# Two heads per instruction in a stick-breaking attention stage

**Profiler page.** How to read it: one execution, slowest core, us unless ns; L and a number is a source line. 1 busy time by engine, 2 the same in 40 slices (tenths; PEclk the granted TensorE clock), 3 DMA queues, 4 the chain that set the end, 5 groups by cost and what they waited for, 6 DMA issues and landing times.

```text
span 2384.9 us, 28293 instructions
## 1 busy us (share of the span) xinstructions
PE 2263.8 (95%) x10366; PEld 1787.7 (75%) x10366; DVE 960.4 (40%) x1433; ACT 842.1 (35%) x1410; POOL 975.8 (41%) x435
## 2 busy tenths in 40 slices
PE   8999999997899899999998999999998879999997
PEld 6888887874446688888785888888877548888886
DVE  3112347356773511234764321134523663211345
ACT  4222235324763422223523322222333663322222
POOL 4444444551002644444452354444344323544442
PEclk9999999998989999999998999999999889999999
DMA  4222232430001222223231132322232002332221
GB/s 182 96 97 93 101 110 88 134 114 32 1 1 54 88 88 106 88 106 106 79 116 54 71 123 88 106 88 103 74 106 71 1 1 71 106 106 88 106 88 71
DMA packets 29801, 202.67 MB, mean 85 GB/s; under 512 B 3360, under 2 KB 4000, under 8 KB 6048
## 3 DMA queue, kind: packets, MB, share of 16 engines
q1 hardware_dynamic: 28800, 198.55, 23.7%
q10 hardware_dynamic: 928, 3.14, 0.4%
HBM read 198.54 MB, written 2.10 MB: 84 GB/s over the span
## 4 chain that ended last, share of the span: by engine, by line
PE 85%; DVE 7%; ACT 4%; issue 3%; POOL 1%; DMA 1%; SPq 0%; ACTq 0%; DVEq 0%; POOLq 0%
PE PS L888 26%; PE PS L889 26%; PE PS L890 26%; DVE ACC L1348 1%; PE PS L1197 1%; PE PS L1290 1%; PE PS L1166 1%; DVE NMAX L1562 1%; PE PS L1278 1%; DVE TMP L1428 1%; PE PS L1125 1%; POOL X L445 1%; PE PS L957 1%; DMA RAW<-wstream 1%; ACT PT L687 1%
## 5 line engine op out<-in xcount | busy, mean ns | idle before, releaser
L420 POOL TENSOR_TENSOR WL<-RAW,WH 128x1024 fp32r<-128x1024 f32 x368 | 909.4, 2475 | 1296.6 <-ACT WH L486 1296.6
L888 PE MATMUL PS<-XH,WH 128*128 128x512 f32 (+1 forms) x2200 | 863.4, 392 | 29.3 <-DVE XL L1340 21.9
L890 PE MATMUL PS<-XH,WL 128*128 128x512 f32 (+1 forms) x2200 | 852.6, 388 | 0.0
L889 PE MATMUL PS<-XL,WH 128*128 128x512 f32 (+1 forms) x2200 | 852.5, 388 | 0.0
L486 ACT ACTIVATE WH<-RAW 128x1024 fp32r<-128x1024 f32 x368 | 388.6, 1060 | 1275.3 <-PE PS L890 1231.3
L888 PEld LDWEIGHTS PS<-XH,WH 128*128 128x128 f32 x2200 | 415.3, 189 | 123.9 <-POOL WL L420 19.0
L889 PEld LDWEIGHTS PS<-XL,WH 128*128 128x128 f32 x2200 | 415.6, 189 | 86.4 <-issue 4.1
L890 PEld LDWEIGHTS PS<-XH,WL 128*128 128x128 f32 x2200 | 415.1, 189 | 84.5
L888 PE MATMUL PS<-HH,WH 128*128 128x512 f32 x672 | 261.4, 389 | 0.0
L889 PE MATMUL PS<-HL,WH 128*128 128x512 f32 x672 | 261.4, 389 | 0.0
L890 PE MATMUL PS<-HH,WL 128*128 128x512 f32 x672 | 261.4, 389 | 0.0
(11 more groups left out here) (193 smaller groups left out, 1632.9 us busy)
## 6 DMA issues: line engine op xcount, KB each, us to landing
RAW<-wstream SPq DMA_DIRECT2D x183, 1024.0 KB, 4.8
X<-xT SPq DMA_DIRECT2D x4, 512.0 KB, 9.0
WORK<-memT ACTq DMA_DIRECT2D x2, 1024.0 KB, 5.8
outT<-WORK SPq DMA_DIRECT2D x8, 256.0 KB, 2.1
RAW<-wstream SPq DMA_DIRECT2D x2, 512.0 KB, 5.8
PB<-WORK ACTq DMA_DIRECT2D x8, 127.8 KB, 2.3
CST<-consts SPq DMA_DIRECT2D x1, 912.0 KB, 11.8
WORK<-constsb SPq DMA_DIRECT2D x1, 256.0 KB, 13.0
```

Of the source, the lines that this page charges most:

```text
L420: pool.tensor_tensor(WL[:, s, :, :].rearrange("p a b -> p (a b)"), RAW[:, s, :], WH[:, s, :, :].rearrange("p a b -> p (a b)").bitcast(F), ...
L888: pe.matmul(o, wh, xh, start=start, stop=False)
L889: pe.matmul(o, wh, xl, start=False, stop=False)
L890: return pe.matmul(o, wl, xh, start=False, stop=stop)
```

**Old kernel.**

| | us |
|---|---|
| Median of three runs (2386.8 to 2389.04) | 2387.18 |
| The profiled execution | 2386.68 |
| Its span | 2384.9 |
| TensorE matmul busy in the span | 2263.8 |
| DVE busy | 960.4 |
| ScalarE busy | 842.1 |
| POOL busy | 975.8 |

**Reference program.**

```python
for blk in range(s_len // BLOCK_Q):          # blocks of 128 queries
    z = jnp.einsum("bhtd,bhsd->bhts", qb, kb) * scale
    causal = s_idx < t_idx
    log_not = jnp.where(causal, jax.nn.log_sigmoid(-z), 0.0)
    tail = lax.cumsum(log_not, axis=3, reverse=True) - log_not
    log_a = jax.nn.log_sigmoid(z) + tail
    a = jnp.where(causal, jnp.exp(log_a), 0.0)
    outs.append(jnp.einsum("bhts,bhsd->bhtd", a, vb))
```

**Change tried.** A pair (two heads of a chunk, one key block) takes the place of a step. Clip, Exp, Ln, maximum, rounding, subtraction and weights are one instruction for both heads, with a tile of two banks or slots. The strict mask is added to the scores on TensorE ahead of the clip, and the product with the mask on DVE goes. The parts XH and XL of a pair are put at other columns of the slots in odd chunks, and a rounding waits for tails of an earlier chunk only. The lags are 2 and 3 pairs in place of 4 and 6 steps. The number of tail matmuls stays.

```diff
-LAG_T = 4
-LAG_V = 6
-SBANKS = 6
+LAG_T = 2
+LAG_V = 3
...
+        LT = sb("LT", [P, 2, S])
...
-        ASLOT = [PB[:, 2, :], PB[:, 3, :], W[:, 20, :], W[:, 21, :]]
-        ESLOT = [PT[:, 0, :], PT[:, 1, :], TMP[:, 0, :], TMP[:, 1, :]]
+        ASLOT = [PB[:, 2:4, :], W[:, 20:22, :]]
+        ESLOT = [PT[:, 0:2, :], TMP[:, 0:2, :]]
+
+        LSLOT = [PB[:, 0:2, :], LT[:, :, :]]
+
+        def sb_cols(p, width):
+
+            at = (p // 4 % 2) * (P, 2 * P, 0, 0)[p % 4]
+            return slice(at, at + width)
+
+        def sb_bank(p):
+            return slice(2 * (p % 3), 2 * (p % 3) + 2)
+
+        def sb_x(p):
+            return slice(2 * (p % 4), 2 * (p % 4) + 2)
...
-        SBSTEPS = [(2 * c + r, j) for c in range(6) for j in range(NT - 1, -1, -1) for r in range(2)]
+        SBPAIRS = [(c, j) for c in range(6) for j in range(NT - 1, -1, -1)]
...
-                for t, (h, j) in enumerate(SBSTEPS):
+                for p, (c, j) in enumerate(SBPAIRS):
                     w = S - j * P
-                    pool.wait_ge(sb_hi, t + 1)
-                    pool.tensor_tensor(XL[:, t % 8, 0:w], PB[:, t % 2, 0:w], XH[:, t % 8, 0:w].bitcast(F),
+                    pool.wait_ge(sb_hi, p + 1)
+                    pool.tensor_tensor(XL[:, sb_x(p), sb_cols(p, w)], LSLOT[p % 2][:, :, 0:w],
+                                       XH[:, sb_x(p), sb_cols(p, w)].bitcast(F),
                                        ALU.subtract).then_inc(sb_lo, 1)
...
+            def sb_exp_ln(p):
+
+                e = ESLOT[p % 2][:, :, 0:S - SBPAIRS[p][1] * P]
+                act.wait_ge(sb_clip, p + 1)
                 act.activation(e, e, ACT.Exp).then_inc(sb_exp, 1)
-                act.wait_ge(sb_exp, t + 1)
+                act.wait_ge(sb_exp, p + 1)
                 act.activation(e, e, ACT.Ln, bias=1.0).then_inc(sb_ln, 1)
 
-            def sb_round(t):
-
-                w = S - SBSTEPS[t][1] * P
-                act.wait_ge(sb_l, t + 1)
-                if t >= 8:
-                    act.wait_ge(sb_tri, t - 1)
-                act.activation(XH[:, t % 8, 0:w], PB[:, t % 2, 0:w], ACT.Copy).then_inc(sb_hi, 1)
...
+            def sb_round(p):
+
+                w = S - SBPAIRS[p][1] * P
+                act.wait_ge(sb_l, p + 1)
+                c = p // 4 - (p % 4 < 2)
+                if c > 0:
+                    act.wait_ge(sb_tri, 8 * c)
+                act.activation(XH[:, sb_x(p), sb_cols(p, w)], LSLOT[p % 2][:, :, 0:w], ACT.Copy).then_inc(sb_hi, 1)
+
+            def sb_weights(p):
+                w = S - SBPAIRS[p][1] * P
+                act.wait_ge(sb_tri, 2 * p + 2)
+                if p >= 2:
+                    act.wait_ge(sb_pv, 2 * p - 2)
+                act.activation(ASLOT[p % 2][:, :, 0:w], PS[:, sb_bank(p), 0:w], ACT.Exp).then_inc(sb_a, 1)
+
+            for p in range(n + LAG_T):
+                if p >= LAG_T:
+                    sb_weights(p - LAG_T)
+                if p < n:
+                    sb_exp_ln(p)
+                if 1 <= p <= n:
+                    sb_round(p - 1)
...
+            def sb_scores(p):
+                c, j = SBPAIRS[p]
+                if p >= 3:
+                    pe.wait_ge(sb_a, p - 2)
+                for r in range(2):
+                    f = slice(DH * r, DH * r + DH)
+                    pe.matmul(PS[:, 2 * (p % 3) + r, 0:S - j * P], W[f, 8 + c, j * P:(j + 1) * P],
+                              Q[f, c, j * P:S], start=True, stop=False, skip_group_check=True)
+                for r in range(2):
+                    pe.matmul(PS[:, 2 * (p % 3) + r, 0:P], IDB, CSB[:, B_STRICT:B_STRICT + P], start=False,
+                              stop=False, skip_group_check=True).then_inc(sb_qk, 1)
+
+            def sb_tail(p):
+
+                c, j = SBPAIRS[p]
                 w = S - j * P
...
+                pe.wait_ge(sb_lo, p + 1)
+                for r in range(2):
+                    bank = PS[:, 2 * (p % 3) + r, :]
+                    for n in range(NT - j):
+                        col, width, m = n * P, w - n * P, SUMS[:, 1 if n == 0 else 0, :]
+                        for part in (XH, XL):
+                            mm = pe.matmul(bank[:, col:w], m, part[:, 2 * ((p - n) % 4) + r, sb_cols(p - n, width)], start=False,
+                                           stop=n == NT - j - 1 and part is XL, skip_group_check=True)
+                    mm.then_inc(sb_tri, 1)
...
+            for p in range(n + LAG_V):
+                if p < n:
+                    sb_scores(p)
+                if 0 <= p - LAG_T < n:
+                    sb_tail(p - LAG_T)
+                if p >= LAG_V:
+                    sb_values(p - LAG_V)
...
-                chain(dve.tensor_tensor(lt[:, 0:w], ESLOT[t % 4][:, 0:w], PS[:, t % SBANKS, 0:w], ALU.max))
-                dve.tensor_tensor(lt[:, 0:P], lt[:, 0:P], CST[:, K_MASK:K_MASK + P], ALU.mult).then_inc(sb_l, 1)
...
+                lt = LSLOT[p % 2]
+                dve.tensor_tensor(lt[:, :, 0:w], ESLOT[p % 2][:, :, 0:w], PS[:, sb_bank(p), 0:w],
+                                  ALU.max).then_inc(sb_l, 1)
+
+            for p in range(n + LAG_V + 2):
+                if p < n:
+                    sb_clip_(p)
+                if 1 <= p <= n:
+                    sb_soft(p - 1)
```

More of the change, by code:

```diff
@@ L838, in _ @@
             project("projB")
[L839 to L843, removed]
+            n = len(SBPAIRS)
+            def sb_exp_ln(p):
+                e = ESLOT[p % 2][:, :, 0:S - SBPAIRS[p][1] * P]
+                act.wait_ge(sb_clip, p + 1)
                 act.activation(e, e, ACT.Exp).then_inc(sb_exp, 1)
-                act.wait_ge(sb_exp, t + 1)
+                act.wait_ge(sb_exp, p + 1)
@@ L1269, in _ @@
             pe.wait_ge(turned, FLIPS[max(FLIPS)]["c"])
[L1271 to L1283, removed]
-                w = S - j * P
[L1285 to L1293, removed]
@@ L1295, in sb_values @@
-            def sb_values(t):
-                h, j = SBSTEPS[t]
-                c = h // 2
+            n = len(SBPAIRS)
+            def sb_scores(p):
[9 more added lines that the diff above has]
+                              stop=False, skip_group_check=True).then_inc(sb_qk, 1)
@@ L1298, in sb_values @@
+            def sb_values(p):
+                c, j = SBPAIRS[p]
                 w = S - j * P
-                pe.wait_ge(sb_a, t + 1)
-                if h % 2 == 0 and j == NT - 1 and c >= 2:
+                pe.wait_ge(sb_a, p + 1)
+                if j == NT - 1 and c >= 2:
                     pe.wait_ge(sb_o, c - 1)
-                r = slice(DH * (h % 2), DH * (h % 2) + DH)
-                pe.matmul(PS[r, 6 + c % 2, j * P:S], V_SB[:, j, h * DH:(h + 1) * DH], ASLOT[t % 4][:, 0:w],
-                          start=j == NT - 1, stop=j == 0, skip_group_check=True).then_inc(sb_pv, 1)
@@ L1306, in _ @@
-            pe.wait_ge(sums_ready, 1)
[L1307 to L1317, removed]
+                for r in range(2):
+                    f, h = slice(DH * r, DH * r + DH), 2 * c + r
+                    pe.matmul(PS[f, 6 + c % 2, j * P:S], V_SB[:, j, h * DH:(h + 1) * DH],
+                              ASLOT[p % 2][:, r, 0:w], start=j == NT - 1, stop=j == 0,
+                              skip_group_check=True).then_inc(sb_pv, 1)
@@ L1678, in _ @@
             project("projB", "kv")
-            n = len(SBSTEPS)
+            n = len(SBPAIRS)
             def sb_take(c):
@@ L1683, in sb_take, with sb_clip_, sb_soft @@
                 dve.tensor_copy(W[:, c, :], PS[:, 6 + c % 2, :]).then_inc(sb_o, 1)
[L1685 to L1690, removed]
-                                  ALU.min).then_inc(sb_clip, 1)
[L1693 to L1699, removed]
-                chain(dve.tensor_tensor(lt[:, 0:w], ESLOT[t % 4][:, 0:w], PS[:, t % SBANKS, 0:w], ALU.max))
-                dve.tensor_tensor(lt[:, 0:P], lt[:, 0:P], CST[:, K_MASK:K_MASK + P], ALU.mult).then_inc(sb_l, 1)
[L1703 to L1710, removed]
+            def sb_clip_(p):
+                w = S - SBPAIRS[p][1] * P
+                dve.wait_ge(sb_qk, 2 * p + 2)
+                if p >= 2:
+                    dve.wait_ge(sb_l, p - 1)
+                dve.tensor_scalar(ESLOT[p % 2][:, :, 0:w], PS[:, sb_bank(p), 0:w], SPW, None,
+                                  ALU.min).then_inc(sb_clip, 1)
+            def sb_soft(p):
+                w = S - SBPAIRS[p][1] * P
+                dve.wait_ge(sb_ln, p + 1)
+                if p >= 2:
+                    dve.wait_ge(sb_lo, p - 1)
+                lt = LSLOT[p % 2]
[6 more added lines that the diff above has]
+                    sb_soft(p - 1)
+                d = p - LAG_V - 1
+                if 0 <= d < n and d % 4 == 3:
+                    sb_take(d // 4)
             low_o("outB", range(5))
```

**Forecast.** The stick-breaking stage was taken to be bound by a serial round trip per pair: ScalarE 70, POOL 37, tails 60, hand-overs 7, filling and draining 4 us make 178 in place of 112; 62 us more taken, 2449 us, range 2427 to 2474.

**Outcome.** The kernel now needs 2.4% more time.

The changed kernel took 2445.21 us (median of four, 2442.56 to 2449.11) where the kernel before took 2388.11 us beside it (2386.8 to 2391.06). The ratio is 1.0239, with a 95% interval from 1.0224 to 1.0254: 57 us slower.

What follows compares the result with a forecast made beforehand.

Steps and rivals of the forecast that it cites:

- the stage becomes serial: Stick-breaking stage, about 1829.7 to 1941.7 us: each pair runs ScalarE, POOL, TensorE's tails, ScalarE again; 178 us in place of 112.
- serial ring: Stick-breaking stage: weights wait for tails, tails for subtraction, subtraction for rounding, with nothing else for ScalarE, over 24 pairs.
- ScalarE's instructions: Stick-breaking stage: 96 instructions instead of 192 take about 70 us instead of 88.
- POOL's subtractions: Stick-breaking stage, on POOL: they take 37 us instead of 42.
- Three hand-overs per pair: Between engines in the stick-breaking stage: about 0.1 us each, an estimate, 7 us over 24 pairs.
- Filling and draining: Start and end of the stick-breaking stage's pipeline: 4 us.
- the sum, 178 us: Stick-breaking stage: ScalarE 70, POOL 37, tails 60, hand-overs 7, filling and draining 4 us, in place of 112 us.
- the 60 us for the tails: TensorE, 240 tail matmuls: eight in 1.42 us fast or 2.54 slow, hence 43 to 76 us; 60 taken for more idling.
- The work that was removed: Stick-breaking stage: ScalarE about 70 us instead of 88, POOL 37 instead of 42, DVE's 26.9 us of mask products go.
- The wait that was removed: ScalarE's rounding in the stick-breaking stage: its 25.0 us of waiting for the tails' last matmul goes.
- The way to the other side: Stick-breaking stage: ScalarE works on under subtraction and tails, its 70 us plus some 8 set it; about 2353 us; faster 0.05.

**Why the prediction was right.**

The prediction was that the stage becomes serial and the kernel about 62 us slower, at 2449 us; the kernel took 2445.21 us, 57 us more than the kernel before.

**The main cause.** In the changed kernel ScalarE, which takes its instructions in order, has the weights of a pair right behind the rounding of the same pair. The weights need the tails, the tails POOL's subtraction, the subtraction the rounding. So in every pair ScalarE stands still for a subtraction and the tails of both heads: 100.0 us of waiting in 24 pairs, where before it lost some 32 us in all (25.0 of them ahead of the rounding). That the order does it was shown from both sides. The kernel before, with its one-head instructions and only ScalarE's order changed to that of the changed kernel, took 2429.87 us, 38.4 us more than the 2391.5 us beside it. The changed kernel with only the weights moved to the end of ScalarE's turn took 2409.6 us, a ratio of 1.0079 instead of 1.0239: some 37 of the 57 us came back, and the wait for the tails fell to 12.3 us. The remaining third of the loss goes with the pair-wide pieces: with POOL's subtraction and the wait for it apart for each head again, the changed kernel took 2430.51 us, about what the kernel before took with the order alone. That the two parts add up to the 57 us is read from these two runs, and no single run shows it.

**The terms of the sum.** The stage was added up as a serial ring. ScalarE's instructions were put at 70 us; their durations in the changed kernel are 69.3 us (17.5 Exp, 17.7 Ln, 17.3 rounding, 16.9 weights), but neighbours overlap a little, so that they take 64.8 us of the stage. POOL's subtractions were put at 37 us and took 36.8. The tails were put at 60 us and took 59.5 by the 24 pieces of the chain. Three hand-overs per pair were put at 7 us; in the chain they are 0.07, 0.04 and 0.02 us long, 3 us over 24 pairs. Filling and draining were put at 4 us, and about 4 us is what the stage's 168.9 us leave beside ScalarE's 64.8 us and its 100.0 us of waiting. So the mechanism was right and the sum, 178 us, was 9 us too long, mostly by the overlap and the hand-overs.

Two things brought the forecast nearer than its terms deserved, and both are luck. The sum makes the stage 66 us longer, of which the prediction took 62 without giving a reason. And the 60 us for the tails were a choice between 43 and 76 us, which price all 240 matmuls by the eight of the widest step; the fast rows of all four steps in the kernel before (0.37, 0.60, 0.96 and 1.42 us per head) make only 40 us, so that with the right widths the same middle would have come out lower.

**The work that was removed.** Clip, Exp, Ln and the rest in half as many instructions and no product with the mask: this is real, ScalarE's busy time in the stage fell from 77.59 to 66.10 us and DVE's from 72.56 to 40.93. It did not make up for the round trip, and neither engine had been full: ScalarE was busy for 77.59 of 112 us before. What the saved ScalarE time is worth by itself inside the serial ring, no run separates. The Trainium skill, Perfetto Trace Analysis, Optimizing Scalar/DVE Operations, says of ScalarE and VectorE: "Grouping and performing larger operations can improve throughput if the engine is saturated", and that where these engines are not saturated but cause bubbles on others, breaking instructions up may let work be completed sooner. The trace agrees with the second half, here for a piece of POOL's: with the subtraction in two pieces again, and each head's tails waiting for their own piece only, the changed kernel took 2430.51 us, some 17 us less. The first half no run here shows, as none of these engines was saturated.

**The wait that was removed.** The rounding's 25.0 us of waiting for an earlier tail are gone from the profile, and they bought nothing. With that wait put back into the changed kernel the time was 2447.74 us, ratio 1.0234 against 1.0239, with the waits for the tails at 51.9 and 40.6 us in both over the same 167 us. By the time of a rounding ScalarE has already waited for those tails, for the weights. In the kernel before with only the order changed, the rounding has no idle time either, with the old slots. The wait moved to the instruction ahead of it.

**The way to the other side.** The prediction allowed about 2353 us if ScalarE could work on under the subtraction and the tails. The order forbids that, and the best order that was tried did not reach it: with the weights at the end of the turn the kernel took 2409.6 us, and a new wait of 48.3 us for the clip stands in the place of about half of the 100.0 us. The scores of a pair need two of six banks, which the weights three pairs earlier set free, and both heads' scores, masks and one clip lie between these weights and the next Exp. That this ring is what is left of the loss is read from the waits; no run took it away.

**What later expectations got wrong.** The order alone, in the kernel before, had been expected to cost some 25 us and cost 38.4, since the weights waited 2.7 us a pair in place of 1.7. With Exp and Ln between rounding and weights, 2417 us were expected and 2436.75 measured. The error was to take the larger of two sums over the whole stage. The wait for the tails vanished in the short pairs and stayed in the wide ones (53.0 us left), and the clip's wait of 34.6 us came on top.

**What is open.** How much of the loss the lower clock of TensorE makes was not separated by a run. By the fast rows of the kernel before, summed by width as above, the 240 tail matmuls would take 40 us; they took 59.5 us in the changed kernel, so some 19 us by this estimate. Those 19 us are part of what ScalarE waits for. That the clock is lower because the ring leaves TensorE idle for longer is a reading, and no run shows it.

**What to carry to other kernels.**

Count, on each engine that takes its instructions in order, what stands between an instruction and the next one that needs its result back from other engines: when a pipeline is regrouped into wider pieces, a lag of 4 steps turned into 2 pairs can leave nothing in between, though it covers the same data. Before merging instructions to save their fixed cost, see whether the engine is full; if its idle time ends on another engine, a wider piece makes the round trip longer (some 17 us here, for one instruction per pair). And a wait that leaves one line of the profile is saved only if the sum of that engine's waits falls.

**What was not expected of the hardware.**

The clock of TensorE fell within the stage in a nearly fixed pattern. In the changed kernel the granted clock over the stage was 0.70, before 0.83, a mixture of its levels of 1.2 GHz (0.50) and 2.4 GHz (1.00). The four tails of a first pair took 0.68 us in every chunk and the eight of a second 1.15 or 1.16 us in five chunks of six, at a granted clock of 1.00; the twelve of the third pair took 3.26 or 3.27 us in every chunk, at 0.50. Single matmuls of that pair show it (start us, us; changed kernel, TensorE in order of time), and behind them one of the same 256 columns in the kernel before, at 1.00:

```profile
1907.59 0.69 PE L1311 MATMUL PS<-XH,SUMS 128*128 128x384 f32 x1 [3.54 <-POOL XL L468]
1908.07 0.52 PE L1311 MATMUL PS<-XL,SUMS 128*128 128x384 f32 x1
1908.39 0.41 PE L1311 MATMUL PS<-XH,SUMS 128*128 128x256 f32 x1
```

```profile
1868.56 0.28 PE L1290 MATMUL PS<-XH,SUMS 128*128 128x256 f32 x1
```

The clock did not fall in the gaps of this chunk, but a little behind them. TensorE was idle for 1.66 us up to 1901.11 us, worked at 1.00 again, and the granted clock fell to 0.50 at 1903.0 us, ahead of the 3.54 us gap. It rose to 1.00 at 1913.2 us, when TensorE had worked without a break since 1907.59; it was 1.00 through a gap of 2.48 us, fell at 1916.7 us, in the midst of the fourth pair's tails, and rose at 1920.1 us. In four chunks of six it stayed at 0.50 from the third pair nearly to the end of the fourth pair's tails. With the weights at the end of ScalarE's turn the sixteen tails of a fourth pair took as little as 2.56 us, at 1.00; in the changed kernel they took 4.31 to 4.97 us. The Trainium skill, TensorE: Matmul & The Clock Gate, What's actually happening, says that the throttled level is the default and activity releases it; the trace agrees in so far as both rises of this chunk came when TensorE had worked without a break, since 1907.59 and since 1915.85 us.

Nearly half of the time of DVE's mask product was waiting for POOL. The 128x128 product took 561 ns on average in the kernel before, 26.9 us for 48. Of these, 21 took 0.29 us each. The other 27 started while an instruction of POOL was running, and every one of them ended 0.14 or 0.15 us after that instruction, as here (kernel before, start us, us):

```profile
1878.13 1.00 POOL L455 TENSOR_TENSOR XL<-PB,XH 128x384 fp32r<-128x384 f32 x1 [0.86 <-ACT XH L854]
1878.39 0.89 DVE L1701 TENSOR_TENSOR PB<-PB,CST 128x128 f32<-128x128 f32 x1
```

Both operands of the product lie in SBUF. The clip, which reads PSUM, kept its time in the 12 cases in which it started under a subtraction. In the kernel before with only ScalarE's order changed, 42 of the 48 took 0.29 us, and the average was 369 ns.
